# Eight-core decoder trunk: output banks for every second pool product, and paired norm statistics

### What is the reference?

```python
def swiglu(h, w_gate, w_up, w_down):
    return (silu(h @ w_gate) * (h @ w_up)) @ w_down          # 1024 -> 2816 -> 1024

def pool_mixer(u, ...):                                      # windows 2, 4, 8, 16
    for g, w in enumerate(POOL_WINDOWS):                     # a group is 256 channels
        outs.append((window_mean(u[g], w) - u[g]) @ w_group[g])
    return concat(outs) * scale

for i in range(4):
    x = x + 0.5 * rmsnorm(swiglu(rmsnorm(x, g[0])), g[1])
    mixer = conv_mixer if i % 2 == 0 else pool_mixer
    x = x + rmsnorm(mixer(rmsnorm(x, g[2])), g[3])
    x = x + 0.5 * rmsnorm(swiglu(rmsnorm(x, g[4])), g[5])
```

### What does the change do?

Bookkeeping of PSUM goes from pairs to single banks (`end`), so that a pool product can take any two banks. In a gate/up phase the products of groups 0 and 2 go into the two output banks; those of groups 1 and 3, and all outside gate/up phases, stay in the turn of the pairs. `side` may place two TensorE steps after one block where it placed one. Within `side`, a statistic isn't placed while the chain of the pair's other tile stands at one of its four steps ahead of the same statistic (its sums); within `until` it doesn't wait.

```diff
@@ side
+        self.joint = True
...
-                    if r + LATE > now or pairs == 1:
+                    if r + LATE > now or pairs == 2:
                         break
@@ until
+        self.joint = False
@@ pair
-        return b, self.pair_end.get(b % NPA)
+        return b, self.ends(2 * (b % NPA), 2)
+
+    def ends(self, k, n):
+        assert "open" not in self.end[k:k + n]
+        return [e for e in self.end[k:k + n] if e]
+
+    def leave(self, k, n, event):
+        self.end[k:k + n] = [event] * n
@@ stat
-            return [("pe", lambda ch: self.when(ch["sum"]) if self.free_rs else None, st), rq(half)]
+            def ready(ch):
+                r = self.when(ch["sum"])
+                for o in self.chains:
+                    if o is not ch and o["si"] == si and o["t"] // 2 == t // 2 and len(o["todo"]) in range(len(todo) + 1, len(todo) + 5):
+                        return None if self.joint else r
+                return r if self.free_rs else None
+            return [("pe", ready, st), rq(half)]
@@ px
-                ch["b"], prev = self.pair()
+                if self.phase == "gu" and g % 2 == 0:
+                    ch["k"], prev = 2 * NPA, self.ends(2 * NPA, 2)
+                else:
+                    b, prev = self.pair()
+                    ch["k"] = 2 * (b % NPA)
+                self.leave(ch["k"], 2, "open")
@@ tensor_program, px
-                        mm = q(pe.matmul(psa[b + i][:, 0:TS], ...
+                        mm = q(pe.matmul(bank[s["k0"] + i][:, 0:TS], ...
```

More of the change, by code:

```diff
@@ L83, in __init__ @@
         self.xd_end = {}
-        self.bank = {}
-        self.pair_end = {}
+        self.end = [None] * (2 * NPA + NPO)
+        self.phase = None
         self.sum_of = None
@@ L323, in st @@
             ch["s"], ch["s_free"] = self.free_rs.popleft()
-            ch["b"], prev = self.pair()
+            b, prev = self.pair()
+            ch["k"] = 2 * (b % NPA)
+            self.leave(ch["k"], 2, "open")
             pe = "pe_s", self.count("pe_s")
-            self.add("st", t=t, p=ch["b"], prev=prev, sums=ch["sum"])
-            self.run("pe", 0.2, prev, ch["sum"], out=pe)
+            self.add("st", t=t, k0=ch["k"], prev=prev, sums=ch["sum"])
+            self.run("pe", 0.2, *prev, ch["sum"], out=pe)
             ch["hfree"] = ch["pe"] = pe
@@ L332, in go @@
                 ln, r = ("act_l", self.count("act_l")), ("act_r", self.count("act_r"))
-                self.add("rq", s=ch["s"], p=ch["b"], half=half, at=ch["pe"], ln=ln, free=ch["s_free"])
+                self.add("rq", s=ch["s"], k0=ch["k"], half=half, at=ch["pe"], ln=ln, free=ch["s_free"])
                 self.run("act", 0.57 + self.act_table("ln"), ch["pe"], ch["s_free"], out=ln)
                 self.run("act", 0.52, ln, out=r)
-                self.pair_end[ch["b"] % NPA] = ln
+                self.leave(ch["k"], 2, ln)
                 ch["r_at"] = r
@@ L442, in go @@
             def go(ch):
-                ch["b"], prev = self.pair()
+                if self.phase == "gu" and g % 2 == 0:
+                    ch["k"], prev = 2 * NPA, self.ends(2 * NPA, 2)
+                else:
+                    b, prev = self.pair()
+                    ch["k"] = 2 * (b % NPA)
+                self.leave(ch["k"], 2, "open")
                 ch["pe"] = "pe_s", self.count("pe_s")
-                self.add("px", t=t, g=g, p=ch["b"], prev=prev, j=l // 2, d_at=ch["d"][g])
-                self.run("pe", 0.6, prev, ch["d"][g], out=ch["pe"])
+                self.add("px", t=t, g=g, k0=ch["k"], prev=prev, j=l // 2, d_at=ch["d"][g])
+                self.run("pe", 0.6, *prev, ch["d"][g], out=ch["pe"])
                 ch["hfree"] = self.pw_end = ch["pe"]
@@ L452, in go @@
                 ch["a_at"] = "act_p", self.count("act_p", 2)
-                self.add("pa", g=g, p=ch["b"], a=ch["a"], j=l // 2, d_at=ch["d"][3], at=ch["pe"])
+                self.add("pa", g=g, k0=ch["k"], a=ch["a"], j=l // 2, d_at=ch["d"][3], at=ch["pe"])
                 self.run("act", 1.12, ch["pe"], ch["d"][3], out=ch["a_at"])
-                self.pair_end[ch["b"] % NPA] = ch["a_at"]
+                self.leave(ch["k"], 2, ch["a_at"])
             return "!act", lambda ch: 0.0, go
@@ L495, in out_step @@
         o = self.n["pe_o"]
-        prev = self.bank.get(o % NPO)
-        s = self.add(k, o=o, prev=prev, eng=eng, n=self.count("pe_o"), en=self.count(eng + "_o"), **f)
-        self.bank[o % NPO] = (eng + "_o", s["en"])
+        k0 = 2 * NPA + o % NPO
+        prev = self.ends(k0, 1)
+        s = self.add(k, k0=k0, prev=prev, eng=eng, n=self.count("pe_o"), en=self.count(eng + "_o"), **f)
+        self.leave(k0, 1, (eng + "_o", s["en"]))
         return s
@@ L517, in ffn @@
             ga = {}
+            self.phase = "gu"
             order = [(j, t) for j in seq["gs"] for t in ts]
@@ L533, in ffn @@
                 h = self.h_end[(si, t)]
-                self.run("pe", 0.3, prev, h[0], (("gu", slot), at))
+                self.run("pe", 0.3, *prev, h[0], (("gu", slot), at))
                 for i in range(1, 4):
@@ L539, in ffn @@
                 self.run("dve", 0.54, ("pe_a", pa), ("act_a", aa), out=("dve_a", da))
-                self.pair_end[b % NPA] = "dve_a", da
+                self.leave(2 * (b % NPA), 2, ("dve_a", da))
                 ga[(j, t)] = da
@@ L548, in ffn @@
                 self.acc_of[t], afree[t] = self.take()
+            self.phase = "dn"
             tail = si == len(SUBS) - 1 and p == NPASS - 1
@@ L558, in ffn @@
                 self.now_at = "dn", si, p
-                self.run("pe", 3.28, s["prev"], (("dn", slot), at), out=("pe_o", s["n"]))
+                self.run("pe", 3.28, *s["prev"], (("dn", slot), at), out=("pe_o", s["n"]))
                 self.run("act", 0.48, ("pe_o", s["n"]), *(free or ()), out=("act_o", s["en"]))
@@ L574, in conv @@
         self.add("c0", j=j)
+        self.phase = "conv"
         c_at = {}
@@ L606, in conv @@
                     zend = ("dve_o", f["zend"]) if f["zend"] else None
-                    self.run("pe", 1.19, prev, self.h_end[(si, t)][3], (("gu", gs), gat), out=("pe_a", pa - 1))
+                    self.run("pe", 1.19, *prev, self.h_end[(si, t)][3], (("gu", gs), gat), out=("pe_a", pa - 1))
                     self.run("pe", 1.19, out=("pe_a", pa))
-                    self.run("pe", 1.19, s["prev"], (("dn", ds), dat), out=("pe_o", s["n"]))
+                    self.run("pe", 1.19, *s["prev"], (("dn", ds), dat), out=("pe_o", s["n"]))
                     self.run("act", 0.48, ("pe_a", pa - 1), out=("act_a", aa))
@@ L639, in conv @@
                 self.now_at = "cout", si, p
-                self.run("pe", 1.19, s["prev"], (("dn", slot), at), ("dve_o", b_end[(t, seq["gs"][-1])]), out=("pe_o", s["n"]))
+                self.run("pe", 1.19, *s["prev"], (("dn", slot), at), ("dve_o", b_end[(t, seq["gs"][-1])]), out=("pe_o", s["n"]))
                 self.run("act", 0.48, ("pe_o", s["n"]), *(free or ()), out=("act_o", s["en"]))
@@ L736, in build_program @@
     pso = [nc.alloc_psum_tensor(f"pso{i}", [128, 512], F32) for i in range(NPO)]
+    bank = psa + pso
     names = ["pe_w", "pe_a", "pe_o", "pe_s", "act_a", "act_o", "act_p", "act_q", "act_l", "act_r", "act_z", "act_m", "dve_a", "dve_o", "dve_s",  "dve_p",
@@ L796, in tensor_program @@
                 t, p, b = s["t"], s["p"], 2 * (s["p"] % NPA)
-                if s["prev"]:
-                    q.wait_ge(*at(s["prev"]))
+                for e in s["prev"]:
+                    q.wait_ge(*at(e))
                 q.wait_ge(sem[("gu", s["slot"])], s["w_at"])
@@ L813, in tensor_program @@
                     q.wait_ge(sem["dve_a"], g_at)
-                    mm = q(pe.matmul(pso[s["o"] % NPO][:, 0:TS], lhsT=ringd[:, s["slot"], j * 128:j * 128 + 128],
+                    mm = q(pe.matmul(bank[s["k0"]][:, 0:TS], lhsT=ringd[:, s["slot"], j * 128:j * 128 + 128],
                                      rhs=gt[:, j, s["t"] % 2, :], start=(i == 0), stop=(i == NFC - 1)))
@@ L818, in tensor_program @@
                 t, p, b = s["t"], s["p"], 2 * (s["p"] % NPA)
-                if s["ppair"]:
-                    q.wait_ge(*at(s["ppair"]))
+                for e in s["ppair"]:
+                    q.wait_ge(*at(e))
                 q.wait_ge(sem[("gu", s["gs"])], s["gat"])
@@ L834, in tensor_program @@
                     o_ = (s["c"] % 2) * 1024 + c * 128
-                    mm = q(pe.matmul(pso[s["o"] % NPO][:, 0:TS], lhsT=ringd[:, s["ds"], o_:o_ + 128], rhs=hT[:, t, c, :],
+                    mm = q(pe.matmul(bank[s["k0"]][:, 0:TS], lhsT=ringd[:, s["ds"], o_:o_ + 128], rhs=hT[:, t, c, :],
                                      start=(c == 0), stop=(c == NCH - 1)))
@@ L844, in tensor_program @@
                     q.wait_ge(sem["dve_o"], b_at)
-                    mm = q(pe.matmul(pso[s["o"] % NPO][:, 0:TS], lhsT=ringd[:, s["slot"], o_:o_ + 128], rhs=gt[:, c, s["t"] % 2, :],
```

(26 more changed lines are left out.)

### What did one profiled run look like?

How to read it: one execution, slowest core, us unless ns; L and a number is a source line. 1 busy time by engine, 2 the same in 40 slices (tenths; PEclk the granted TensorE clock), 3 DMA queues, 4 the chain that set the end, 5 groups by cost and what they waited for, 6 DMA issues and landing times.

```text
span 4376.8 us, 68572 instructions; the slowest of 8 cores (4368.3 to 4376.8 us)
## 1 busy us (share of the span) xinstructions
PE 4312.2 (99%) x28780; PEld 2814.1 (64%) x28780; DVE 2080.0 (48%) x3654; ACT 1663.7 (38%) x2666; POOL 642.4 (15%) x1082
## 2 busy tenths in 40 slices
PE   8999999999999999999999999999999999999998
PEld 5666666666666666666666666666666666666665
DVE  3344388442253565563253145882531445654532
ACT  2434245343243454353243233552432334553322
POOL 1000122000101322310100011220001022314000
PEclk9999999999999999999999999999999999999999
DMA  9467669663773367574765485894657643673665
GB/s 162 122 134 139 119 140 202 140 132 69 150 150 67 73 127 153 96 155 87 152 139 99 80 163 95 175 198 102 126 111 135 132 78 87 128 151 81 155 123 105
DMA packets 113124, 550.76 MB, mean 126 GB/s; under 512 B 13072, under 2 KB 13712, under 8 KB 97680
## 3 DMA queue, kind: packets, MB, share of 16 engines
q0 software_dynamic: 88992, 359.44, 49.9%
q1 hardware_dynamic: 23824, 186.93, 13.0%
HBM read 818.28 MB, written 88.88 MB: 207 GB/s over the span
## 4 chain that ended last, share of the span: by engine, by line
PE 91%; DVE 3%; POOL 2%; DMA 2%; issue 2%; ACT 1%; SPq 0%; POOLq 0%; DVEq 0%; ACTq 0%
PE psa L805 54%; PE pso L814 26%; PE psa L827 5%; PE pso L835 2%; PE pso L845 2%; DVE acc L1015 1%; POOL acc L1156 1%; DMA acc<-x_in 1%; DMA ringd<-wd 1%; DMA acc<-spool 0%; POOL zf L1156 0%; DVE acc L1018 0%; PE psa L865 0%; PE psa L857 0%; ACT acc L898 0%
## 5 line engine op out<-in xcount | busy, mean ns | idle before, releaser
L805 PE MATMUL psa<-hT,ringg 128*128 128x352 bf16 x16896 | 2552.7, 313 | 24.2 <-ACT acc L898 9.7
L805 PEld LDWEIGHTS psa<-hT,ringg 128*128 128x128 bf16 x16896 | 1653.4, 98 | 902.3 <-DVE hT L1027 10.0
L954 DVE TENSOR_TENSOR gt<-psa,sa 128x352 bf16<-128x352 f32 x1056 | 549.2, 522 | 1695.3 <-PE psa L805 1656.2
L814 PE MATMUL pso<-gt,ringd 128*128 128x352 bf16 x8448 | 1270.2, 313 | 3.3 <-DMA ringd<-wd 3.3
L814 PEld LDWEIGHTS pso<-gt,ringd 128*128 128x128 bf16 x8448 | 826.3, 98 | 437.8 <-DMA ringd<-wd 4.7
L874 ACT ACTIVATE sa<-psa 128x352 f32<-128x352 f32 x1056 | 489.5, 464 | 1334.5 <-PE psa L805 1325.2
L880 ACT ACTIVATE acc<-pso 128x352 f32<-128x352 f32 x480 | 222.4, 464 | 1082.3 <-PE pso L814 1019.0
L1089 POOL DMA_DIRECT2D ringg<-wg x436 | 231.4, 531 | 2036.0 <-PE psa L805 1988.0
L924 ACT ACTIVATE hT<-acc 128x1408 bf16<-128x1408 f32 x289 | 388.6, 1367 | 57.2 <-DVE acc L1018 48.1
L1015 DVE SCALAR_TENSOR_TENSOR acc<-acc,params_sb,rs 128x352 f32<-128x352 f32 x576 | 318.1, 593 | 92.7 <-ACT rs L890 92.7
L1027 DVE SCALAR_TENSOR_TENSOR hT<-acc,params_sb,rs 128x352 bf16<-128x352 f32 x480 | 254.9, 587 | 74.0 <-ACT rs L890 72.6
(11 more groups left out here) (55 smaller groups left out, 1257.5 us busy)
## 6 DMA issues: line engine op xcount, KB each, us to landing
ringg<-wg POOLq DMA_DIRECT2D x436, 512.0 KB, 8.2
ringd<-wd POOLq DMA_DIRECT2D x180, 704.0 KB, 7.2
xd<-acc SPq DMA_DIRECT2D x54, 1408.0 KB, 7.4
acc<-xd SPq DMA_DIRECT2D x54, 1408.0 KB, 13.7
acc<-x_in SPq DMA_DIRECT2D x10, 1408.0 KB, 13.6
y_o<-acc SPq DMA_DIRECT2D x24, 352.0 KB, 6.8
acc<-x_in SPq DMA_DIRECT2D x4, 704.0 KB, 9.4
acc<-spool SPq DMA_DIRECT2D x8, 304.0 KB, 4.5
```

The costliest lines, as they stand in the source:

```text
L805: mm = q(pe.matmul(psa[b + half][:, 0:TS], lhsT=ringg[:, s["slot"], o_:o_ + 128], rhs=hT[:, t, c, :], start=(c == 0), stop=(c == NCH - 1)))
L814: mm = q(pe.matmul(pso[s["o"] % NPO][:, 0:TS], lhsT=ringd[:, s["slot"], j * 128:j * 128 + 128], rhs=gt[:, j, s["t"] % 2, :], start=(i == 0 ...
L954: q(dve.tensor_tensor(out=gt[:, s["j"], s["t"] % 2, :], in0=psa[2 * (p % NPA) + 1][:, 0:w], in1=sa[:, p % NPA, 0:w], op=ALU.mult)).then_in ...
```

### How fast was the old version?

| | us |
|---|---|
| time, median of 2 runs | 4571.93 |
| the two runs | 4379.36 and 4764.49 |
| the profiled execution: its own time | 4378.43 |
| its span (slowest core) | 4376.8 |
| TensorE (PE) busy | 4312.2 (99%) |
| VectorE (DVE) busy | 2080.0 (48%) |
| ScalarE (ACT) busy | 1663.7 (38%) |
| GpSimd (POOL) busy | 642.4 (15%) |
| granted TensorE clock, each core | 0.996 to 0.997 |

### Did it help?

The edit hardly moved the run time (+0.46%).

| | before | after |
|---|---|---|
| median of the runs | 4384.14 us (11 runs) | 4402.82 us (12 runs) |
| lowest | 4379.36 us | 4399.48 us |
| span of the slowest core | 4376.8 us | 4399.6 us |
| ratio of times | | 1.0046, 95% interval 1.0034 to 1.0058 |

The kernel became slower by 0.46%, some 20 us. In some executions of any of these kernels the cores of one die, or of both, get a lower TensorE clock and take longer, and the ratios leave out those in which that is over 1%; that is why the median before stood at 4571.93 us from two runs.

What follows compares the result with a forecast made beforehand. The prediction took TensorE, busy 99% of the span, to bound the kernel. From 4378.4 us it took 10.6 us for pool products and added 8 us for joint statistics: 4376 us, range 4352 to 4398 us.

Steps and rivals of the forecast that it cites:

- The limit: Whole kernel: TensorE, busy 99% of the span, bounds it nearly everywhere; only its idle time on PSUM pairs can be won.
- the price of the joint statistics: Gate/up phases: two statistics take two of three pairs, so the next block stalls 0.4 us, 20 places, plus 8 us.
- The saved table loads: ScalarE: two thirds of pairs join, some 80 loads of 1.28 us go, 103 us of ScalarE, none reaching the end.
- The gain at the pool products: TensorE's waits at pool products, 21.2 us: two of four products in idle output banks take half away, minus 10.6 us.
- Lateness: Statistics waiting some 3 us for the other tile's sums have slack, as tiles are wanted a pass later; no cost.
- The way to the other side: Nearly all 72 pairs join in gate/up phases, blocks after them wait 1.3 us for table loads: 4461 us; chance 0.02.

### Why was the prediction wrong?

The forecast was 4376 us, no change to speak of, in a range of 4352 to 4398 us. The kernel took 4402.82 us, 0.46% (0.34 to 0.58%) more than before.

**The main cause.** The new wait of a statistic for the pair's other tile puts the two statistics one gate/up block apart in 18 places, and in each the next block stands 1.08 us for a PSUM pair that the first statistic's Ln hasn't read: 19.5 us of idle time. With this wait as the only change the kernel took 1.0048 times as long (1.0029 to 1.0068) with the same 18 waits; with this wait alone taken out of the change, 0.9991 (0.9977 to 1.0004) and none of them.

**The limit was named rightly.** TensorE's stream of matmuls bounds the kernel, and only idle time on PSUM pairs could move. TensorE's waits sum to 52.3 us before and 70.9 us after in the profiled executions, 18.6 of the 22.8 us between their spans (4376.8 and 4399.6). The rest is mostly in its busy time, 4312.2 and 4316.2 us. Some 2.9 of these 4.0 us belong to the same 18 places: from the start of the second statistic to the next matmul 1.39 us pass, where 0.15 pass without a wait, so a place costs 1.24 us of the stream, some 22 us in all. Only 1.08 us of it count as idle, since the 0.31 us of the statistic itself count as busy to their end. The 22 us fit the kernel with this wait as the only change, whose lowest time was 4400.41 against 4378.21 us.

**The step that failed: the price of the joint statistics.** I took the two statistics to be placed back to back, with 0.4 us for the gated product of VectorE in 20 places: 8 us. They never were back to back. The planner releases the first as soon as the other tile's last sum is placed in the order, but the second only when that sum has ended 1.5 us ago by its estimate, so the first goes one block ahead. The count of places was near, 18 for 20. Their price was 1.08 us of idle time each, 19.5 us and not 8 in all, and the wait was for ScalarE and not for VectorE: from the start of the block between, 1.39 us to its gate half, then silu 0.47, table load 1.28 and Ln 0.56 with short handoffs, 3.7 us to the release, while TensorE is through with the block and the second statistic in about 2.7. That price could be read before: the timeline showed Ln ending 3.87 us after its statistic, behind a silu, with a slack of only one microsecond to the 4.9 us at which the pair came round. Putting the Ln ahead of that silu left the statistics one block apart and took the waits away; cores with a granted clock of 0.996 then took 4368.8 to 4370.0 us (4 spans), against 4392.6 to 4399.6 us (57 spans) in the changed kernel.

**The saved table loads.** I expected some 80 table loads saved on ScalarE, and no gain in time from them. The first failed: the loads for Ln only went from 116 to 115. So the second was never tried. The Trainium skill, ScalarE: Activation LUTs, "Table sets: the hidden batching unit", says to batch activations by set and not by function. Here the two Ln/Exp pairs had a silu between them, so waiting for each other batched next to nothing, as the 115 loads show.

**The gain at the pool products.** I put 10.6 us on two of four products leaving the pairs. With the output banks as the only change the waits there fell from 21.2 to 11.5 us, and the lowest time by 11.6 us, though the interval of the ratio (0.9960 to 1.0005) includes no change; cores at the same granted clock of 0.997 took 4361.8 us in the median against 4373.1. So the term fits that part alone. In the whole change the waits were 10.6 + 8.4 = 19.0 us, a gain of 2.2. I had put no price on the second TensorE step per block, which the diff also brings: with banks and second step but no waiting statistics, 16.6 us were left at the same lines, and the lowest time was 8.0 us above that of the banks alone. That this step is what gave the gain back is likely, not shown by itself: the kernel with the second step alone had 25.7 us of such waits, but no core with a granted clock above 0.994 to compare in time.

**Lateness was priced at nothing, and costs little.** I held that a statistic can wait some 3 us as tiles are wanted a pass later. With statistics held back further, to two blocks apart, the waits for Ln went and no new ones came, and the two shortest executions took 4380.17 and 4380.44 us. With no waiting statistic at all, and the rest of the change kept, the five shortest executions took 4374.57 to 4377.84 us; what the 3 to 6 us between them come from stays open.

**The way to the other side.** I priced it at 1.3 us for every one of 72 pairs, 4461 us, and gave it little. It was the right kind of wait, for a Ln behind a table load, in a quarter of the places. Had I given a wait of 1.08 us to the 20 places that I had counted already, the sum would have been 4378 + 22 - 11 = 4389 us, and a range as wide as mine around it would have held 4403.

The Trainium skill, Perfetto Trace Analysis, "Optimization Strategy", says that a gap repeating for a stretch on the engine that should be saturated can mean there isn't enough PSUM for the next tile. The 18 waits of 1.08 us are such gaps, and they are waits for a PSUM pair. The runs add that they went without more PSUM, by moving the Ln and Exp of a statistic ahead of one silu in ScalarE's order.

### What carries over to other kernels?

When buffers go round in turn, price a reordering by the distance at which a buffer comes back, and set that against the whole way to its release, with what stands ahead of the reader in its engine's queue; an engine busy 38% of the time still holds a buffer too long if the reader queues behind something that isn't ready. Ahead of making work wait in order to batch it, look whether the order will really put it side by side: the count of table loads tells at once. Time each part of a joint change alone, since here one part won about what it was meant to and another lost twice that.

### What did the runs show of the hardware?

A switch of ScalarE's tables cost little more than the load itself. In the changed kernel the silu ended at 362.78 us, the load took from 362.79 to 364.07 and Ln began at 364.09: 1.31 us from end to start, and the same in all 115 places where a load stands ahead of Ln. The Trainium skill, ScalarE: Activation LUTs, "What ACT_TABLE_LOAD costs", gives about 1283 ns for the load, which the trace matches, and with a drain some 2.66 us in all for every switch to a different set; here the trace shows 1.31 us, and the measurement decides.

In this kernel, whose activations carry the wait themselves, the load didn't wait for what the activation behind it waits for. With Ln placed ahead of the silu, its table load began at 359.65 us, 0.51 us before the statistic that Ln reads, and Ln began at 360.95 us, 0.02 us after the load; 81 of the loads for Ln on that core began ahead of their statistic. So the order of the queue decides whether 1.28 us fall into idle time or onto the path.
